# Forgetting attention: q and k split once for 128 partitions, their halves placed by on-chip transfers

## The chip, the cores and the metric

The kernel runs on one core of a Trainium2 chip. The metric is the device time of one execution in microseconds (us); the lower the better. The engines named below are TensorE (PE; PEld is its weight load), VectorE (DVE), ScalarE (ACT), GpSimd (POOL) and SyncE (SP). SP issues nearly all transfers, in the order of its program.

## The reference

A trunk of two layers over 512 tokens of width 1024. Each layer is half a SwiGLU, a mixer, and half a SwiGLU, each behind an RMSNorm. The mixer of layer 0 is forgetting attention (FoX), with 16 heads of 64 channels; that of layer 1 is a windowed attention, which the change doesn't touch. All of it is float32.

```python
def fox_mixer(x, w_in, b_f, w_o):
    proj = x @ w_in
    q, k, v, f_logit = jnp.split(proj, [D, 2 * D, 3 * D], axis=-1)
    log_f = jax.nn.log_sigmoid((f_logit + b_f).astype(F32))
    c = jnp.cumsum(log_f, axis=1).transpose(0, 2, 1)
    ...
        s = jnp.einsum('bhqd,bhkd->bhqk', qb, k, preferred_element_type=F32) * scale
        s = s + cb[..., None] - c[:, :, None, :]
        s = jnp.where(pb[:, None] >= k_pos[None, :], s, -jnp.inf)
        p = jax.nn.softmax(s, axis=-1)
        return jnp.einsum('bhqk,bhkd->bhqd', p.astype(v.dtype), v)
    ...
    return (o @ w_o).astype(x.dtype)
```

## The kernel before

**Precision.** Every float32 operand is held as two parts: hi, a rounded copy that ACT writes (`w_hi`, `u_hi`, `wide_hi`), and lo, the rest, that DVE writes by a subtraction (`w_lo`, `u_lo`, `wide_lo`). A product is three matmuls (hi hi, hi lo, lo hi; `products`, L426 to L434, so that nearly all of PE's rows carry L432).

**Weights.** They come in units of 512 KB. SP loads a unit into one of four `raw` slots (`load`, L304 to L307), once the unit four places earlier is split, by the semaphore `w_ready`. ACT and DVE split it (`step`: L993 and L1396) into one of two slots, and PE uses it.

**The heads of FoX.** A loop over t = 0 to 16, written out in the program of each engine, runs the heads; the heads 2j and 2j + 1 are the pair j and come from one projection of 128 rows for q and one for k. In step t, PE computes the scores of head t and the value products of head t - 1, and fills in between with the projection for the next pair (q of pair j + 1 when t = 2j, k when t = 2j + 1). Its order within a step is a list (L824 to L835): two pieces of the filling projection, the scores of the last row block (128 x 512, the first of L778's), one piece, the scores of the next block, one piece, a transposition of the probabilities of head t - 1 (L790), and so on. `("v", 2)` is the value product for the third key block; it waits until DVE has `pt_lo(2)`.

**Placing q and k.** The projection of a pair holds the even head in partitions 0 to 63 and the odd one in 64 to 127. DVE scales it into `scaled` (`project_scaled`, L1628 for q, L1631 for k). A score matmul contracts over 128 partitions: 64 of one part of q beside 64 of the other part, so that hi and lo meet in one matmul. So each half (`own`) is written at three places of `wide_hi` and `wide_lo`, 64 partitions at a time, at the columns `FOX_Q_AT` and `FOX_K_AT`. For q these are hi in the head's own partitions, hi once more in the partitions `beside`, and lo in its own partitions of `wide_lo`. In the kernel before, the rounded copies are ACT's (`project_hi`, L1158; `project_copy`, L1167) and the rests are DVE's (`project_lo`, L1639), two instructions of 64 x 512 for each. Where the place for lo is `wide_hi[beside]`, as for k, the second copy goes to `wide_lo[own]`.

**Order in a step t < 14.** ACT: `pt_hi(0)`, two exponentials, `pt_hi(1)`, two exponentials (L1230), `project_hi`, `pt_hi(2)`, `pt_hi(3)`, `project_copy`, the output's hi (L1259), `step`. DVE: two maxima, `pt_lo(0)`, two maxima, `project_scaled`, `pt_lo(1)`, `pt_lo(2)`, `pt_lo(3)` (L1681), `project_lo`, the scaling of the probabilities (L1712, L1716), the output's lo (L1723), `step`. `pt_hi` and `pt_lo` (L1224, L1681) split the transposed probabilities for the value products. PE waits for q and k before the scores of every head:

```python
                                pe.wait_ge(qk_copied, 2 * j + 2)
                                pe.wait_ge(qk_ready, 2 * j + 2)
```

Of the kernel before, what the change touches and what calls it, by code (L numbers as in the profile page):

```python
# [10 lines left out]
ALU = mybir.AluOpType  # L11
# [18 lines left out]
RAW = 4  # L30
# [44 lines left out]
def build(nc, x, gains, ffn_in, ffn_out, mix_w, fox_b, swa_bq, swa_bk, swa_bv, sinks, y):  # L75
    ctx = ExitStack()
    with ctx:
# [14 lines left out]

        FOX_Q_AT = [[9216, 9216], [9728, 10240]]
        FOX_K_AT = [10752, 11264]
        raw = sb("raw", [P, RAW, UNIT])
        w_hi = sb("w_hi", [P, SPLIT, UNIT], F32R)
        w_lo = sb("w_lo", [P, SPLIT, UNIT], F32R)
# [86 lines left out]
        qk_scaled = sem("qk_scaled")  # L184
        qk_hi_ready = sem("qk_hi_ready")
        qk_copied = sem("qk_copied")
        qk_ready = sem("qk_ready")
        scored = sem("scored")
        nmax_ready = sem("nmax_ready")
# [97 lines left out]
        @block.sync  # L287
        def _(sp):
            def load_x(g):

                sp.dma_start(x_piece(g), x.rearrange("(t p) d -> p t d", p=P)[:, :, 2 * g * P:2 * (g + 1) * P])\
                  .then_inc(x_loaded[g], 16)

            def load_small():

                sp.dma_start(bf[:, :], fox_b).then_inc(small_loaded, 16)
                sp.dma_start(bq[:, :], swa_bq).then_inc(small_loaded, 16)
                sp.dma_start(bk[:, :], swa_bk).then_inc(small_loaded, 16)
                sp.dma_start(bv[:, :], swa_bv).then_inc(small_loaded, 16)
                for par in range(2):  # L300
                    sp.dma_start(sink[64 * par:64 * par + 64, :], sinks[par:par + 1, :].to_broadcast([64, PAIRS]))\
                      .then_inc(small_loaded, 16)

            def load(slot, src, cols, wait=None):  # L304
                if wait is not None:
                    sp.wait_ge(w_ready, wait)
                sp.dma_start(raw[:, slot, 0:cols], src).then_inc(raw_loaded[slot], 16)  # L307

            def load_ffn(f):
                base = FFN_BASE[f]  # L310

                def load_in(i):
                    for r in range(IN_UNITS):
                        load((base + r) % RAW, ffn_in[f, i, r], UNIT, base + 4 * i + r - RAW + 1)

                def load_first():

                    x_tokens = x.rearrange("(t p) d -> p t d", p=P)
                    sp.dma_start(raw[:, 0, 0:512], ffn_in[0, 0, 0][:, 0:512]).then_inc(raw_begun, 16)
                    sp.dma_start(x_piece(0)[:, :, 0:P], x_tokens[:, :, 0:P]).then_inc(x_begun, 16)  # L320
                    sp.dma_start(raw[:, 0, 512:UNIT], ffn_in[0, 0, 0][:, 512:UNIT]).then_inc(raw_loaded[0], 16)
                    sp.dma_start(x_piece(0)[:, :, P:2 * P], x_tokens[:, :, P:2 * P]).then_inc(x_loaded[0], 16)
                    for n in range(1, IN_UNITS):
                        load(n, ffn_in[0, 0, FIRST_ORDER[n]], UNIT)
                        load_x(n)
                    load_small()

                if f == 0:
                    load_first()
                else:  # L330
                    load_in(0)
                with sp.Fori(1, IN_BODIES) as i:
                    load_in(i)
                out = base + IN_BODIES * IN_UNITS
                with sp.Fori(0, (KB // 2) * len(OUT_KBS) // RAW) as i:
                    for r in range(RAW):
                        load((out + r) % RAW, ffn_out[f, i, r], OUT_COLS, out + 4 * i + r - RAW + 1)

            def load_mixer(base, first, units):
                for n in range(units):  # L340
                    load((base + n) % RAW, mix_w[first + n], UNIT, base + n - RAW + 1)

            load_ffn(0)
            load_mixer(FOX_BASE, 0, FOX_UNITS)
            load_ffn(1)
            load_ffn(2)
            load_mixer(SWA_BASE, FOX_UNITS, SWA_UNITS)
            load_ffn(3)
            for t in range(TB):
                for half_d in range(2):  # L350
                    sp.wait_ge((y_scaled_dve, y_scaled_act)[half_d], t + 1)
                    sp.dma_start(y[t * P:(t + 1) * P, half_d * 512:(half_d + 1) * 512],
                                 raw[:, t, half_d * 512:(half_d + 1) * 512]).then_inc(y_stored, 16)
            sp.wait_ge(y_stored, 16 * 2 * TB)
# [70 lines left out]
        def _(pe):  # L425
# [305 lines left out]
            def fox(nn):  # L731
# [90 lines left out]
                for t in range(HEADS + 1):  # L822
# [17 lines left out]
                    for s in steps:  # L840
                        if s == "f":
                            if fillers in allowed:
                                next(fill, None)
                            fillers += 1
                        elif s[0] == "s":
                            if s[1] == 3:
                                if t == 0:
                                    pe.wait_ge(decay_placed, 1)
                                    pe.wait_ge(v_ready, TB + 1)
                                pe.wait_ge(picked, t + 1)  # L850
                                pe.wait_ge(qk_copied, 2 * j + 2)
                                pe.wait_ge(qk_ready, 2 * j + 2)
                            if t:
                                pe.wait_ge(expd, TB * t)
                            score(t, s[1])
                        elif s[0] == "t":
                            turn(t - 1, s[1])
                        else:
                            value(t - 1, s[1])
# [126 lines left out]
        def _(act):  # L986
# [162 lines left out]
            def step(n):  # L1149
                split_next(n + 1, n, 0, 0)  # L1150

            def project_hi(count, j, is_q):

                act.wait_ge(qk_scaled, count)
                for par in range(2):
                    own = slice(64 * par, 64 * par + 64)
                    at = FOX_Q_AT[par][j % 2] if is_q else FOX_K_AT[par]
                    last = act.activation(wide_hi[own, at:at + SEQ], scaled[own, :], ACT.Copy)  # L1158
                last.then_inc(qk_hi_ready, 1)

            def project_copy(j, is_q):

                for par in range(2):
                    own = slice(64 * par, 64 * par + 64)
                    at = FOX_Q_AT[par][j % 2] if is_q else FOX_K_AT[par]
                    to = wide_hi[beside(par), at:at + SEQ] if is_q else wide_lo[own, at:at + SEQ]
                    last = act.activation(to, scaled[own, :], ACT.Copy)  # L1167
                last.then_inc(qk_copied, 1)

            def fox(nn):  # L1170
                n = FOX_BASE
# [5 lines left out]
                for k in range(1, V_UNITS):  # L1177
# [27 lines left out]
                    if k == 4:  # L1205
                        for m in range(2):
                            step(n)
                            n += 1
                            project_hi(m + 1, 0, m == 0)
                            project_copy(0, m == 0)  # L1210


                for t in range(HEADS + 1):
# [32 lines left out]
                        exp(0)  # L1246
                        exp(1)
                    if j + 1 < PAIRS:
                        act.wait_ge(scored, TB * (t + 1))
                        project_hi(t + 3, j + 1, b == 0)  # L1250
                    if t:
                        pt_hi(2)
                        pt_hi(3)
                    if j + 1 < PAIRS:
                        project_copy(j + 1, b == 0)
                    if t:
                        par, jo = (t - 1) % 2, (t - 1) // 2
                        act.wait_ge(pv_done, TB * t)
# [132 lines left out]
        def _(dve):  # L1391
# [212 lines left out]
            def fox(nn):  # L1604
# [17 lines left out]
                def project_scaled(n, is_q, count):  # L1622
                    if count:
                        dve.wait_ge(qk_ready, count)
                        dve.wait_ge(qk_copied, count)
                    dve.wait_ge(unit_used, n + 1)
                    if is_q:
                        dve.scalar_tensor_tensor(out=scaled, in0=bank[0][:, :], scalar=QSCALE, in1=rstd_row[:, :],  # L1628
# [1 line left out]
                    else:  # L1630
                        dve.tensor_tensor(scaled, bank[1][:, :], rstd_row[:, :], ALU.mult).then_inc(qk_scaled, 1)  # L1631

                def project_lo(count, j, is_q):
                    dve.wait_ge(qk_hi_ready, count)
                    for par in range(2):
                        own = slice(64 * par, 64 * par + 64)
                        at = FOX_Q_AT[par][j % 2] if is_q else FOX_K_AT[par]
                        to = wide_lo[own, at:at + SEQ] if is_q else wide_hi[beside(par), at:at + SEQ]
                        last = dve.tensor_tensor(to, scaled[own, :], f32(wide_hi[own, at:at + SEQ]), ALU.subtract)  # L1639
                    last.then_inc(qk_ready, 1)  # L1640

                for k in range(1, V_UNITS):
                    step(n)
# [21 lines left out]
                    if k == 4:  # L1665
                        for m in range(2):
                            step(n)
                            project_scaled(n, m == 0, m)
                            n += 1
                            project_lo(m + 1, 0, m == 0)  # L1670

                for t in range(HEADS + 1):
                    j = t // 2
# [28 lines left out]
                        project_scaled(n, b == 0, t + 2)  # L1702
                    if t:
                        pt_lo(1)
                        pt_lo(2)
                        pt_lo(3)
                    if j + 1 < PAIRS:
                        project_lo(t + 3, j + 1, b == 0)
                    if t < HEADS:

                        dve.wait_ge(expd, TB * (t + 1))
# [223 lines left out]
```

## Time and profile before

| what | value |
|---|---|
| device time, median of 3 runs | 1889.77 us (1886.86 to 1890.77) |
| device time of the profiled execution | 1891.8 us |
| its span | 1890.0 us |
| the heads' loop of FoX, from the first score on | 440.3 to about 606 us of the span |
| one step t of the loop, t = 2 to 13 | 10.2 us |

The span runs from the first instruction's start to the last one's end, so 1.8 us of the profiled execution lie around it. Times of single instructions below are from that execution. An instruction's row gives its start in us from the span's start and its length; a row with "xN" merges N instructions that follow each other.

### The profile page before, as it was taken

What the parts mean: (1) busy time and instruction counts of PE and PEld (TensorE: products, weight loads), DVE (VectorE), ACT (ScalarE), POOL (GpSimd) and SP (SyncE); (2) the same over time, 40 slices, a digit from 0 to 9 for tenths busy, and PEclk for the clock granted to TensorE, in tenths of its full rate; (3) what the DMA queues carried; (4) which work ended last, traced back from release to release, by engine and by line L of the source; (5) the groups of instructions that cost most, each with busy time, mean ns of one, the idle gap of its engine ahead of it and who ended that gap; (6) DMA issues with size and microseconds to landing.
All of it is one profiled execution on the core that took longest, in us unless ns stands there. A gap on an engine that the chain in (4) does not pass through costs nothing.

```text
span 1890.0 us, 24133 instructions
## 1 busy us (share of the span) xinstructions
PE 1864.4 (99%) x8779; PEld 1534.4 (81%) x8779; DVE 927.0 (49%) x1336; ACT 718.7 (38%) x1177; POOL 24.5 (1%) x44
## 2 busy tenths in 40 slices
PE   9999999999998999999999999999999999999998
PEld 6888888877776888888888888888887788888888
DVE  5444434356886544444334444433478644444332
ACT  4223223246775423222333322323378432322332
POOL 1000000000000000000000000000000000000000
PEclk9999999999999999999999999999998999999999
DMA  4222223321111222222333222223311122222332
GB/s 158 99 100 94 92 87 105 121 97 65 52 56 41 99 95 100 90 98 86 102 112 105 95 100 94 89 96 105 117 56 57 68 100 89 99 100 84 97 102 86
DMA packets 55881, 174.36 MB, mean 92 GB/s; under 512 B 6672, under 2 KB 9232, under 8 KB 55824
## 3 DMA queue, kind: packets, MB, share of 16 engines
q1 hardware_dynamic: 55680, 173.57, 27.0%
q8 instruction: 36, 0.59, 0.1%
q14 instruction: 21, 0.17, 0.0%
q10 hardware_dynamic: 144, 0.03, 0.0%
HBM read 171.48 MB, written 2.10 MB: 92 GB/s over the span
## 4 chain that ended last, share of the span: by engine, by line
PE 95%; ACT 2%; DVE 1%; issue 1%; DMA 0%; POOL 0%; SPq 0%; DVEq 0%; POOLq 0%; ACTq 0%
PE bank L432 90%; PE bank L778 1%; PE bank L790 1%; ACT scratch L1322 1%; PE bank L888 0%; ACT wide_hi L1278 0%; ACT wide_hi L1270 0%; DMA scratch<-x_dram 0%; PE bank L458 0%; PE bank L492 0%; ACT w_hi L993 0%; PE bank L495 0%; PE bank L501 0%; DVE w_lo L1396 0%; PE bank L902 0%
## 5 line engine op out<-in xcount | busy, mean ns | idle before, releaser
L1396 DVE TENSOR_TENSOR w_lo<-raw,w_hi 128x1024 fp32r<-128x1024 f32 (+1 forms) x343 | 392.4, 1144 | 821.1 <-ACT w_hi L993 819.9
L993 ACT ACTIVATE w_hi<-raw 128x1024 fp32r<-128x1024 f32 (+1 forms) x343 | 341.3, 995 | 846.4 <-PE bank L432 843.9
L432 PE MATMUL bank<-u_hi,w_hi 128*128 128x512 f32 (+1 forms) x1592 | 630.7, 396 | 0.3 <-DVE w_lo L1396 0.3
L432 PE MATMUL bank<-u_hi,w_lo 128*128 128x512 f32 (+1 forms) x1592 | 620.7, 390 | 0.0
L432 PE MATMUL bank<-u_lo,w_hi 128*128 128x512 f32 (+1 forms) x1592 | 620.5, 390 | 0.0
L432 PEld LDWEIGHTS bank<-u_hi,w_lo 128*128 128x128 f32 (+1 forms) x1592 | 298.4, 187 | 63.8
L432 PEld LDWEIGHTS bank<-u_hi,w_hi 128*128 128x128 f32 (+1 forms) x1592 | 298.7, 188 | 61.1 <-issue 1.1
L432 PEld LDWEIGHTS bank<-u_lo,w_hi 128*128 128x128 f32 (+1 forms) x1592 | 298.7, 188 | 59.4 <-issue 1.0
L432 PE MATMUL bank<-wide_hi,w_hi 128*128 128x512 f32 (+1 forms) x816 | 317.0, 388 | 0.7 <-issue 0.4
L432 PE MATMUL bank<-wide_lo,w_hi 128*128 128x512 f32 (+1 forms) x816 | 315.3, 386 | 0.0
L432 PE MATMUL bank<-wide_hi,w_lo 128*128 128x512 f32 (+1 forms) x816 | 315.1, 386 | 0.0
L432 PEld LDWEIGHTS bank<-wide_hi,w_hi 128*128 128x128 f32 x816 | 153.7, 188 | 32.9 <-issue 1.3
L432 PEld LDWEIGHTS bank<-wide_hi,w_lo 128*128 128x128 f32 x816 | 153.7, 188 | 31.0
L432 PEld LDWEIGHTS bank<-wide_lo,w_hi 128*128 128x128 f32 x816 | 153.7, 188 | 30.0
L1083 ACT ACTIVATE wide_hi<-scratch 128x512 f32 (+1 forms) x88 | 54.4, 633 | 139.9 <-DVE scratch L1511 139.9
L1515 DVE TENSOR_TENSOR wide_lo<-scratch,wide_hi 128x512 f32 (+1 forms) x88 | 57.0, 690 | 12.9 <-ACT wide_hi L1083 12.5
L1500 DVE TENSOR_TENSOR scratch<-bank,rstd_row 128x512 f32<-128x512 f32 x88 | 56.4, 682 | 1.5 <-PE bank L501 1.5
L1511 DVE TENSOR_TENSOR scratch<-scratch 128x512 f32<-128x512 f32 x88 | 56.5, 683 | 0.0
L1505 DVE TENSOR_TENSOR scratch<-bank,rstd_row 128x512 f32<-128x512 f32 x88 | 56.4, 682 | 0.0
L1077 ACT ACTIVATE scratch<-scratch 128x512 f32<-128x512 f32 x88 | 50.3, 616 | 1.8 <-DVE scratch L1500 1.6
L432 PE MATMUL bank<-wide_hi 128*64 128x128 f32 (+3 forms) x128 | 35.1, 287 | 12.6 <-DVE wide_lo L1809 5.1
L1681 DVE TENSOR_TENSOR wide_lo<-bank,wide_hi 128x512 fp32r<-128x512 f32 (+1 forms) x64 | 29.8, 484 | 29.1 <-ACT wide_hi L1224 29.1
(186 smaller groups left out, 1292.3 us busy)
## 6 DMA issues: line engine op xcount, KB each, us to landing
raw<-ffn_in_dram SPq DMA_DIRECT2D x175, 512.0 KB, 3.2
raw<-ffn_out_dram SPq DMA_DIRECT2D x128, 384.0 KB, 2.9
raw<-mix_w_dram SPq DMA_DIRECT2D x51, 512.0 KB, 3.2
y_dram<-raw SPq DMA_DIRECT2D x8, 256.0 KB, 2.7
scratch<-x_dram SPq DMA_DIRECT2D x2, 512.0 KB, 8.7
raw<-ffn_in_dram SPq DMA_DIRECT2D x2, 256.0 KB, 3.5
scratch<-x_dram SPq DMA_DIRECT2D x2, 256.0 KB, 4.7
sq<-x_dram SPq DMA_DIRECT2D x1, 512.0 KB, 10.6
```

Source lines behind the costliest of these rows:

```text
L432: mm = pe.matmul(out, a, b, start=first and k == 0, stop=last and k == n - 1)
L778: pe.matmul(out, part[:, q_at:q_at + P], part[:, k_at:k_at + nk], start=k == 0, stop=False)
L790: mm = pe.transpose(bank[5 + at % 2][:, k * P:(k + 1) * P], prob[t % 2][:, a:a + P], ident[:, :])
L993: act.activation(w_hi[:, slot, 0:cols], raw[:, (base + r) % RAW, 0:cols], ACT.Copy)\
L1077: act.activation(silu_buf[:, c * SEQ:(c + 1) * SEQ], g_scaled_buf[:, c * SEQ:(c + 1) * SEQ], ACT.Silu)\
L1083: act.activation(dyn(wide_hi, 2 * SEQ * i + c * SEQ), up_buf[:, c * SEQ:(c + 1) * SEQ], ACT.Copy)\
L1396: dve.tensor_tensor(w_lo[:, s, 0:cols], raw[:, r, 0:cols], f32(w_hi[:, s, 0:cols]), ALU.subtract).then_inc(w_ready, 1)
L1500: dve.tensor_tensor(g_scaled_buf[:, c * SEQ:(c + 1) * SEQ], bank[c][:, :], rstd_row[:, :], ALU.mult).then_inc(gate_scaled, 1)
L1505: dve.tensor_tensor(up_buf[:, c * SEQ:(c + 1) * SEQ], bank[2 + c][:, :], rstd_row[:, :], ALU.mult).then_inc(up_scaled, 1)
L1511: dve.tensor_tensor(up, up, silu_buf[:, c * SEQ:(c + 1) * SEQ], ALU.mult)\
L1515: dve.tensor_tensor(dyn(wide_lo, 2 * SEQ * i + c * SEQ), up_buf[:, c * SEQ:(c + 1) * SEQ], f32(dyn(wide_hi, 2 * SEQ * i + c * SEQ)), ALU.s ...
L1681: dve.tensor_tensor(wide_lo[:, a:a + cols], bank[5 + at % 2][:, 0:cols], f32(wide_hi[:, a:a + cols]), ALU.subtract).then_inc(pt_ready, 1)
```

## The change

For the pairs j = 1 to 7 (14 halves of work, t = 0 to 13), ACT rounds the whole of `scaled` in one instruction of 128 x 512 into a staging block of 512 columns of `wide_hi` (`FOX_STAGE_AT`), and DVE writes the rest into the same columns of `wide_lo` in one. The second copies of ACT are gone. In their place SP issues six transfers from the staging block to the places in `wide_hi` and `wide_lo`, 64 partitions x 512 columns or 128 KB each: four of hi as soon as hi is there, two of lo after lo. They stand in SP's program ahead of the load of unit 17 + t. PE waits for these transfers at the first score of a pair, ACT for those of the step before ahead of overwriting the staging block. DVE's `project_lo` moves from behind `pt_lo(3)` to ahead of `pt_lo(2)`. ACT's wait for the scores of head t (ahead of its `project_hi`) moves to SP. Pair 0 is placed as before.

```diff
+            def place_qk(t):
+
+                j, is_q = t // 2 + 1, t % 2 == 0
+                stage = slice(FOX_STAGE_AT, FOX_STAGE_AT + SEQ)
+                sp.wait_ge(qk_hi_ready, t + 3)
+                sp.wait_ge(scored, TB * (t + 1))
+                for par in range(2):
+                    own = slice(64 * par, 64 * par + 64)
+                    at = FOX_Q_AT[par][j % 2] if is_q else FOX_K_AT[par]
+                    for to in (wide_hi[own, at:at + SEQ],
+                               wide_hi[beside(par), at:at + SEQ] if is_q else wide_lo[own, at:at + SEQ]):
+                        sp.dma_start(f32(to), f32(wide_hi[own, stage])).then_inc(qk_moved, 16)
+                sp.wait_ge(qk_ready, t + 3)
+                for par in range(2):
+                    own = slice(64 * par, 64 * par + 64)
+                    at = FOX_Q_AT[par][j % 2] if is_q else FOX_K_AT[par]
+                    to = wide_lo[own, at:at + SEQ] if is_q else wide_hi[beside(par), at:at + SEQ]
+                    sp.dma_start(f32(to), f32(wide_lo[own, stage])).then_inc(qk_moved, 16)
+
+            def load_fox():
+
+                for u in range(FOX_UNITS):
+                    t = u - 17
+                    if 0 <= t < 2 * PAIRS - 2:
+                        place_qk(t)
+                    load((FOX_BASE + u) % RAW, mix_w[u], UNIT, FOX_BASE + u - RAW + 1)
...
-                                pe.wait_ge(qk_copied, 2 * j + 2)
-                                pe.wait_ge(qk_ready, 2 * j + 2)
+                                if j == 0:
+                                    pe.wait_ge(qk_copied, 2)
+                                    pe.wait_ge(qk_ready, 2)
+                                else:
+                                    pe.wait_ge(qk_moved, 96 * 2 * j)
...
+            def project_hi(t):
+
+                act.wait_ge(qk_scaled, t + 3)
+                if t:
+                    act.wait_ge(qk_moved, 96 * t)
+                act.activation(wide_hi[:, FOX_STAGE_AT:FOX_STAGE_AT + SEQ], scaled[:, :], ACT.Copy)\
+                   .then_inc(qk_hi_ready, 1)
...
                     if j + 1 < PAIRS:
-                        act.wait_ge(scored, TB * (t + 1))
-                        project_hi(t + 3, j + 1, b == 0)
+                        project_hi(t)
                     if t:
                         pt_hi(2)
                         pt_hi(3)
-                    if j + 1 < PAIRS:
-                        project_copy(j + 1, b == 0)
...
-                        dve.wait_ge(qk_copied, count)
+                        dve.wait_ge(qk_copied, min(count, 2))
...
+                def project_lo(t):
+                    stage = slice(FOX_STAGE_AT, FOX_STAGE_AT + SEQ)
+                    dve.wait_ge(qk_hi_ready, t + 3)
+                    dve.tensor_tensor(wide_lo[:, stage], scaled[:, :], f32(wide_hi[:, stage]), ALU.subtract)\
+                       .then_inc(qk_ready, 1)
...
                     if t:
                         pt_lo(1)
+                    if j + 1 < PAIRS:
+                        project_lo(t)
+                    if t:
                         pt_lo(2)
                         pt_lo(3)
-                    if j + 1 < PAIRS:
-                        project_lo(t + 3, j + 1, b == 0)
```

## Rows read from the trace of the kernel before

**Rows 1.** The page's busy times over the span.
```profile
PE 1864.4 (99%) x8779; PEld 1534.4 (81%) x8779; DVE 927.0 (49%) x1336; ACT 718.7 (38%) x1177; POOL 24.5 (1%) x44
```
**Rows 2.** Stretches: us, busy us of PE, PEld, DVE, ACT, POOL, clock, DMA.
```profile
440.00:572.00 132.00, 132.00 (x744) 102.35 (x743) 109.27 (x233) 100.28 (x231) 8.58 (x14) 1.00 0.15 53
572.00:606.40 34.40, 29.52 (x170) 22.08 (x169) 23.62 (x52) 18.55 (x49) 0.00 (x0) 1.00 0.14 47
```
**Rows 3.** All waits in 440 to 572 us: total, times, longest.
```profile
PEld bank L432 <- DVE wide_lo L1681: 3.6, 12, 0.4
```
**Rows 4.** PE's waits in 572 to 606.4 us.
```profile
PE bank L432 <- DVE wide_lo L1681: 4.6, 7, 1.3
```
**Rows 5.** Timeline of ACT in step t = 7: start, length.
```profile
514.85 1.27 ACT L1158 ACTIVATE wide_hi<-scratch 64x512 fp32r<-64x512 f32 x2
516.15 0.64 ACT L1224 ACTIVATE wide_hi<-bank 128x256 fp32r<-128x256 f32 x2
```
**Rows 6.** Timeline of DVE in step t = 7; the bracket is the idle time before.
```profile
516.57 0.62 DVE L1681 TENSOR_TENSOR wide_lo<-bank,wide_hi 128x256 fp32r<-128x256 f32 x2 [1.58 <-ACT wide_hi L1224]
517.22 1.39 DVE L1639 TENSOR_TENSOR wide_hi<-scratch,wide_hi 64x512 fp32r<-64x512 f32 x2
```
**Rows 7.** Timeline of PE at the end of step 7; the last opens step 8's scores.
```profile
517.05 0.33 PE L432 MATMUL bank<-wide_hi 128*64 128x256 f32 x1
...
519.08 0.40 PE L778 MATMUL bank<-wide_hi 128*128 128x512 f32 x1
```
**Rows 8.** Timeline of step 1, all engines, up to step 2's first score.
```profile
453.56 1.27 ACT L1158 ACTIVATE wide_hi<-scratch 64x512 fp32r<-64x512 f32 x2
...
457.76 0.39 PE L778 MATMUL bank<-wide_hi 128*128 128x512 f32 x1
```
**Rows 9.** Timeline of step 13, all engines, up to step 14's first score.
```profile
576.18 1.27 ACT L1158 ACTIVATE wide_hi<-scratch 64x512 fp32r<-64x512 f32 x2
...
577.89 0.62 DVE L1681 TENSOR_TENSOR wide_lo<-bank,wide_hi 128x256 fp32r<-128x256 f32 x2 [1.57 <-ACT wide_hi L1224]
...
578.37 0.33 PE L432 MATMUL bank<-wide_hi 128*64 128x256 f32 x1 [1.15 <-DVE wide_lo L1681]
...
580.38 0.40 PE L778 MATMUL bank<-wide_hi 128*128 128x512 f32 x1
```
**Rows 10.** The page's costly groups, of the FFN: busy, mean ns.
```profile
L1083 ACT ACTIVATE wide_hi<-scratch 128x512 f32 (+1 forms) x88 | 54.4, 633 | 139.9 <-DVE scratch L1511 139.9
L1515 DVE TENSOR_TENSOR wide_lo<-scratch,wide_hi 128x512 f32 (+1 forms) x88 | 57.0, 690 | 12.9 <-ACT wide_hi L1083 12.5
```
**Rows 11.** SP's waits in 440 to 606 us.
```profile
SPq L307 <- DVE w_lo L1396: 157.4, 15, 18.4
```
**Rows 12.** Timeline of SP at the program's start, nine issues back to back.
```profile
0.74 0.40 SPq L319 DMA_DIRECT2D raw<-ffn_in_dram  x1
...
4.82 1.08 SPq L307 DMA_DIRECT2D raw<-ffn_in_dram  x1
```
**Rows 13.** The fifth of eight output stores: issue ns, start, us to landing.
```profile
L352 SPq DMA_DIRECT2D y_dram<-raw x1: 333/333/333, 1885.5 to 1885.5; - x1
...
DMA to landing us min/median/max: 2.0/2.0/2.0
```
**Rows 14.** The last output store: issue ns, start.
```profile
L352 SPq DMA_DIRECT2D y_dram<-raw x1: 450/450/450, 1886.9 to 1886.9; - x1
```
**Rows 15.** Transfers in 1865 to 1890 us: packets, MB, share of 16 engines.
```profile
q1 hardware_dynamic: 1152, 2.10, 22.5%
...
y_dram<-raw SPq DMA_DIRECT2D x8, 256.0 KB, 2.7
```
**Rows 16.** Transfers in 440 to 606 us, the same columns; issues: KB, us to landing.
```profile
q1 hardware_dynamic: 2304, 8.39, 14.2%
...
raw<-mix_w_dram SPq DMA_DIRECT2D x15, 512.0 KB, 3.2
```
**Rows 17.** The page's transfers: KB each, median us to landing.
```profile
raw<-ffn_out_dram SPq DMA_DIRECT2D x128, 384.0 KB, 2.9
```

## What the change should do to the time: the prediction

> **What bounds the kernel now.** I read the page's busy times first. PE is busy for 1864.4 of 1890 us, DVE for half of the span and ACT for 38% [rows 1]. Time can therefore be won only where PE waits, and relief for ACT or DVE counts only there. The view of stretches then splits the loop of heads. From 440 to 572 us PE is busy without a hole, 132.00 of 132.00, at full clock. From 572 to 606.4 us it is busy for 29.52 of 34.40 [rows 2]. The view of waits agrees: before 572 us it names no wait of PE itself, only 12 late weight loads, 3.6 us in all, behind DVE's `pt_lo` [rows 3]. A late weight load is mostly hidden behind the matmul still running. After 572 us PE waits seven times for `pt_lo`, 4.6 us in all [rows 4]. The changed work ends with step 13, and of those waits only step 13's stand behind it.
>
> Third, I followed one step in the timelines, to see when q and k are ready and when PE asks for them. In step 7, ACT begins to round k at 514.85, and PE opens the next pair's scores at 519.08 [rows 5, 7]. Step 1 has 453.56 and 457.76, step 13 has 576.18 and 580.38 [rows 8, 9]. The distance is 4.20 to 4.23 us each time. In the kernel before, DVE ends the last piece of k at 517.22 + 1.39 = 518.61 [rows 6], 0.47 us ahead of PE. So the placing of k is the one thing here with hardly any spare time. For q there is a whole step more: it is made in an even step and used two steps later.
>
> **What the change removes.** In each of 14 steps ACT runs one rounding of 128 x 512 in place of four of 64 x 512, and DVE one subtraction in place of two. The time doesn't depend on the partitions: two roundings of 64 x 512 take 1.27 us [rows 5], one of 128 x 512 takes 0.63; two subtractions take 1.39 [rows 6], one 0.69 [rows 10]. ACT thus sheds 3 x 0.63 = 1.9 us of a step and DVE 0.7. From 440 to 572 us this is worth nothing, since PE covers it with its own matmuls; the cover is the whole of PE's 10.2 us step. The bound for a gain there is the 3.6 us of late weight loads; I take nothing, because PE shows no wait.
>
> **What it moves.** `pt_hi(2)` comes 0.64 us earlier on ACT. On DVE `project_lo` (0.69) now stands ahead of `pt_lo(2)`. In step 7 hi is ready at 514.85 + 0.63 = 515.48, `project_lo` runs to 516.19, and `pt_lo(2)` begins there instead of at 516.57 [rows 6], 0.38 earlier. In step 13 the same sum gives 576.81, 577.51, and a start 0.38 earlier than 577.89. There PE did stand still for 1.15 us for it, so this gives 0.37 us back [rows 9]. The tail's other waits stay.
>
> **What it adds.** Six transfers of 128 KB per step, each step's on SP's queue, and a wait of PE for all six at the first score of a pair. That wait decides at seven places, t = 2, 4 .. 14, behind the k of the odd steps 1 to 13. The time needed from "hi ready" has four terms.
>
> (a) SP's and PE's wake behind a semaphore: 0.08 us together, an estimate. PE went on at 578.37, 0.48 after `pt_lo(2)` began at 577.89 [rows 9], and of the 0.62 us that this subtraction (128 x 256) and the next (128 x 128) take, the first should have some 0.4.
>
> (b) Five issue gaps until the sixth transfer is issued. One issue alone takes 0.333 [rows 13]. Back to back, the fifth to eighth stores began at 1885.5 and 1886.9, 0.47 apart [rows 13, 14], and nine issues at the start took (4.82 - 0.74) / 8 = 0.51 each [rows 12]. I take 0.47, so 2.35 us; bounds 5 x 0.38 = 1.9 and 5 x 0.51 = 2.55. The lo transfers don't wait longer than this: lo is ready 0.7 us after hi, while the first four issues take 1.9.
>
> (c) The landing of the sixth. No row of before shows an on-chip transfer. A load of 512 KB lands after 3.2 us and keeps the 16 engines busy for 14.2% of 166 us / 15 = 1.57 [rows 16], so 1.63 are fixed. An output store of 256 KB, issued on an idle queue, lands after 2.0 [rows 13] and is busy for 22.5% of 25 us / 8 = 0.70 [rows 15], so 1.3 are fixed. 128 KB should be busy for 0.35, and land after 1.65 by the store, 1.98 by the load, and 2.3 by the straight line through the loads of 512 and 384 KB (3.2 and 2.9) [rows 16, 17]. I take 2.0, nearest to the load, whose target is on-chip memory too.
>
> (d) Queueing: none, since 0.35 busy is less than the 0.47 gap.
>
> That is 0.08 + 2.35 + 2.0 = 4.43 us from "hi ready". PE asks 3.59 us after it (519.08 - 515.48 = 3.60; 3.57 in step 1), so PE waits 0.84 us at six places: 5.0. In step 13 PE comes 0.37 earlier, and the balance is 4.43 - 3.57 = 0.86 more than before. The sum is +5.9 us.
>
> The Trainium skill ("DMA: Bandwidth & Descriptors", Anatomy of one DMA) puts the fixed part at about 2.0 us, mostly the receipt from the target, with HBM the slowest target. The store's row, 1.3 us fixed with HBM as its target, is below that. By the page's formula a transfer of 128 KB takes 2.3 us, and the sum would be about +8.
>
> **Behind the waiting instructions.** Behind PE's wait stands all of PE's work, so a wait there is paid in full; PE has no hole later in the step to take it back. On SP the load of unit 17 + t stands behind the six transfers. It waits anyway for the split at the end of step t (157.4 us of waits in 15 times [rows 11]), which is later than the sixth issue, so it isn't delayed. ACT's new wait (for the transfers of the step before) is met at 515.48 + 4.43 - 10.2 = 509.7, five us before ACT asks.
>
> **The rivals.**
>
> *In time.* The transfers land within the margin and PE waits little or not at all. For it: the bounds 1.9 and 1.65 give 3.63 us against 3.59, a sum of +0.3. Against: back-to-back issues never ran at 0.38 for five in a row. It decides at a need of 4.13 us or less: 6 x 0.54 + 0.56 = 3.8 there, and down to -0.4 (step 13's gain alone). This is the case in which the kernel does not become slower.
>
> *Twice the service time.* A transfer of 64 partitions keeps the engines busy twice as long, 0.70 us for 128 KB, and the six queue up. The last lands 1.3 + 6 x 0.70 = 5.5 after "hi ready", with the wakes 5.58, so PE waits 1.99 us six times, and 2.0 more in step 13: +14. For it: no row shows a 64-partition transfer. Against: the loads and stores shown differ in row length, and their rates agree (512 KB in 1.57, 256 KB in 0.70). The Trainium skill ("SBUF — State Buffer", Door 1: the DMA port swizzle) says that 64 partitions reach 8 of the 16 ports and measured 196 GB/s instead of 328 for them. That is the mechanism of this rival, and no row here bears it out or refutes it.
>
> *Relief counts after all.* All of the 3.6 us of late weight loads goes, with step 13's 0.37, and the transfers are in time: -4.0 us. For it: `pt_lo(2)` does come 0.38 earlier in every step. Against: PE's timeline has no hole that would close.
>
> That the change doesn't do what it says isn't a case here; the instructions leave ACT and DVE in any case.
>
> **How the numbers follow.** I give 0.50 to PE waiting 0.54 to 1.4 us at seven places, 0.31 to "in time", 0.15 to "twice the service time" and 0.04 to "relief". The likeliest is +5.9 us, with a range of its own of +3.8 to +9.4 (a need of 4.13 to 4.93, the latter from 2.55 + 2.3 + 0.08, so 6 x 1.34 + 1.36). On the median of the runs, 1889.8, that is 1895.7; the profiled execution, 1891.8, is 2.0 us above that median, and would become 1897.7. The range for 8 in 10 takes "in time" down to -0.2 and "twice" up to its +14: 1889.6 to 1903.8. About 0.2%, 3.8 us, is what a measurement can tell from no change. Slower by more than that are the first case and "twice", 0.65; within it "in time", 0.31; faster, 0.04.
>
> **What the profile after would show.** Right: L432's waits before 572 us stay at none for `pt_lo`, and the first L778 of an even head waits about 0.8 us for transfers, seven times, so that even steps take 11.0 us and odd ones 10.2; six issues in a row at 0.43 to 0.47 us on SP; 128 KB landing after about 2 us; ACT's and DVE's busy time down by 27 and 10 us; step 13's wait for `pt_lo(2)` down from 1.15 to about 0.8. Wrong: landings that grow from the first to the sixth transfer (they queue, "twice"); no wait at the first L778 ("in time"); or a wait elsewhere, such as for a unit of weights whose load stands behind the transfers on SP, which would put the loss in another place.

## The result, and the profile after

| | before | after |
|---|---|---|
| device time, median | 1888.82 us (4 runs) | 1910.61 us (1908.55 to 1914.17, 4 runs) |
| profiled execution, its span | 1891.8, 1890.0 us | 1908.55, 1906.8 us |

The kernel became slower by 21.8 us, a ratio of 1.0118 [1.0104, 1.0133]. The forecast had the sign and the place, at +5.9 us; the time lies beyond its range.

The page's busy times of the kernel after. ACT is relieved by 28.7 us and DVE by 6.4, against [rows 1]; 27 and 10 were expected (DVE's rests shed 9.4, but its `pt_lo` and its maxima took 2.0 longer). PE is busy 4.7 us longer, though its matmuls are the same in number: some of them ran at a lower clock, as shown below.

```profile
PE 1869.1 (98%) x8779; PEld 1536.0 (81%) x8779; DVE 920.6 (48%) x1322; ACT 690.0 (36%) x1135; POOL 24.5 (1%) x44
```

PE's waits from 430 to 625 us (total, times, longest). Before, the only waits of PE in this stage were those for `pt_lo` [rows 4].

```profile
PE bank L807 <- issue: 14.4, 7, 2.9
PE bank L461 <- DVE wide_lo L1724: 4.2, 7, 1.3
```

L807 is the first score of a pair (L778 before). It waits seven times, as the prediction said of this place: 1.84 or 1.85 us at t = 2 to 10, 2.92 at t = 12, 2.23 at t = 14. "Issue" means that the view found no releaser for it; the matmul's only new condition is the transfers, and in the filled kernel below the view names them.

One such wait, in the timeline of all engines for step 3 (start, length).

```profile
472.65 0.66 ACT L1207 ACTIVATE wide_hi<-scratch 128x512 fp32r<-128x512 f32 x1
473.33 0.46 SPq L356 DMA_DIRECT2D wide_hi<-wide_hi  x1
473.34 0.69 DVE L1682 TENSOR_TENSOR wide_lo<-scratch,wide_hi 128x512 fp32r<-128x512 f32 x1 [0.57 <-ACT wide_hi L1207]
473.84 0.60 SPq L356 DMA_DIRECT2D wide_lo<-wide_hi  x1
474.48 0.60 SPq L356 DMA_DIRECT2D wide_hi<-wide_hi  x1
475.12 0.60 SPq L356 DMA_DIRECT2D wide_lo<-wide_hi  x1
475.76 1.25 SPq L362 DMA_DIRECT2D wide_hi<-wide_lo  x2
476.59 0.40 PE L461 MATMUL bank<-u_hi,w_lo 128*128 128x512 f32 x1
478.41 0.33 SPq L309 DMA_DIRECT2D raw<-mix_w_dram  x1
478.83 0.47 PE L807 MATMUL bank<-wide_hi 128*128 128x512 f32 x1 [1.84 <-issue]
```

ACT has hi ready at 472.65 + 0.66 = 473.31, and SP issues 0.02 later. The issues then begin 0.51, 0.64, 0.64, 0.64 and 0.64 us apart, so that the sixth begins at 476.40. PE goes on at 478.83, 2.43 after that. From "hi ready" to PE's score are 5.52 us. PE would have gone on at 478.83 - 1.84 = 476.99, 3.68 after "hi ready". The load of weights (L309) stands behind it all at 478.41, after a wait for the split that it had before too [rows 11].

The page's row for transfers of the first kind (count, KB each, median us to landing; its other three rows have the same KB and landing):

```profile
wide_hi<-wide_hi SPq DMA_DIRECT2D x42, 128.0 KB, 2.3
```

The view of the DMA queues in 473.3 to 478.4 us (packets, MB, share of the 16 engines):

```profile
q1 hardware_dynamic: 479, 0.79, 67.1%
```

67.1% of 5.1 us over six transfers is 0.57 us of engine time for each, less than the gap of 0.64. They don't queue: in this step the landing is 2.2 us for the first and 2.3 to 2.4 for each of the five after it, without growing.

The waits are not the whole loss. From head 0's first score to head 15's, the loop takes 173.86 us against 150.14 before, 23.7 more, of which the waits are 14.4. The view of stretches shows the rest (length, busy us of PE, PEld, DVE, ACT, POOL, granted clock, DMA share, GB/s).

```profile
456.00:479.70 23.70, 21.38 (x120) 16.56 (x121) 16.15 (x35) 11.35 (x30) 1.22 (x2) 1.00 0.45 114
479.70:483.20 3.50, 3.50 (x12) 2.59 (x11) 1.25 (x2) 0.00 (x0) 0.00 (x0) 0.51 0.38 132
483.20:503.60 20.40, 18.55 (x107) 14.43 (x106) 14.87 (x32) 11.36 (x30) 1.22 (x2) 1.00 0.43 106
503.60:507.10 3.50, 3.50 (x12) 2.54 (x12) 1.25 (x2) 0.00 (x0) 0.00 (x0) 0.51 0.36 138
```

At 479.70, 0.87 us behind the wait shown above, PE's granted clock falls to half (1.2 GHz) for 3.4 us. It does so six times in this loop, at 479.7, 503.6, 527.5, 551.4, 575.3 and 599.2, each time at a wait at L807: four times 0.8 to 0.9 us behind its end, and twice, at t = 12 and 14, in its last 0.2 to 0.4 us. The wait at t = 2 brought no fall. The stretch and the matmul of t = 12:

```profile
575.30:578.80 3.50, 3.16 (x9) 2.09 (x10) 0.69 (x1) 0.00 (x0) 0.00 (x0) 0.51 0.41 142
...
575.64 0.76 PE L807 MATMUL bank<-wide_hi 128*128 128x512 f32 x1 [2.92 <-issue]
```

From the first score of an even head to that of the next, a step with a fall takes 11.80 us instead of 10.20 at the first four places, 1.6 us more, and 1.4 and 1.5 us more at t = 12 and 14: some 9.4 in all. Before, the clock was 1.00 in the whole loop [rows 2]. So 14.4 + 9.4 = 23.8, less 0.4 us by which PE's waits for `pt_lo` are shorter in the loop. That leaves 0.3 us of the 23.7 without a name.

The two profiled executions differ by only 16.8 us, since they also differ in two places that the change doesn't touch: before, the windowed attention ran 10.2 us at half clock (from 1423.5 and 1454.3 us on), after it did not; and the first score came at 437.11 us instead of 440.26.

### The profile page after: what moved, and what is told of

It is laid out like the page before. It is cut to its first block, busy times and chain, and to the rows that moved or that the text cites. A ratio compares the mean times of both kernels' runs of the same rounds, so it can differ in the third digit from the quotient of the medians.

```text
span 1906.8 us, 24160 instructions
## 1 busy us (share of the span) xinstructions
PE 1869.1 (98%) x8779; PEld 1536.0 (81%) x8779; DVE 920.6 (48%) x1322; ACT 690.0 (36%) x1135; POOL 24.5 (1%) x44
## 4 chain that ended last, share of the span: by engine, by line
PE 94%; ACT 2%; issue 1%; DVE 1%; DMA 0%; POOL 0%; SPq 0%; DVEq 0%; POOLq 0%; ACTq 0%
PE bank L461 90%; PE bank L807 1%; PE bank L819 1%; ACT scratch L1359 0%; PE bank L920 0%; ACT wide_hi L1315 0%; ACT wide_hi L1307 0%; PE bank L487 0%; ACT w_hi L1025 0%; PE bank L524 0%; PE bank L521 0%; PE bank L530 0%; PE bank L808 0%; DMA scratch<-x_dram 0%; PE bank L934 0%
## 5 line engine op out<-in xcount | busy, mean ns | idle before, releaser
L1264 ACT ACTIVATE wide_hi<-bank 128x512 fp32r<-128x512 f32 (+1 forms) x64 | 28.4, 446 | 84.0 <-PE bank L819 83.9
```

The costliest lines, as they stand in the source:

```text
L1264: act.activation(wide_hi[:, a:a + cols], bank[5 + at % 2][:, 0:cols], ACT.Copy)\
```

## The experiments

Each kernel is the one after with the edit shown, unless the text says otherwise; its time is compared with the kernel before on the same chip.

**Only q by transfers.** For odd t, k is split and placed by ACT and DVE as before.

```diff
-                    if 0 <= t < 2 * PAIRS - 2:
+                    if 0 <= t < 2 * PAIRS - 2 and t % 2 == 0:
                         place_qk(t)
...
```

> Only q goes by transfers; k is placed by ACT and DVE as before. Theory 'late k': the whole loss comes from PE asking for k's transfers about 1.8 us before they have landed, at seven places, and from the stretches at half clock that follow those waits. q has a step of 10 us to spare, so no first score of a pair waits, the clock stays whole in the heads' loop, and the time is that of the kernel before within 2 us (-1 to +2). Rival 'the transfers themselves': they disturb PE's operands, the loads or SP's queue whoever waits for them; half of them are left, so about half of the 21.8 us stays, 8 to 12 us over before.

Measured: 1886.99 us against 1888.04, 0.9996 [0.9987, 1.0005]. PE's waits from 430 to 625 us are those of before; no first score waits, and the clock stays at 1.00 in the loop.

```profile
PE bank L461 <- DVE wide_lo L1748: 5.0, 8, 1.3
```

So the whole loss is k's. The relief of ACT and DVE in every second step, with 42 transfers on SP's queue, is worth nothing that the times can tell: in the trace the loop from head 0's first score to head 15's takes 149.37 us, 0.8 less than before.

**k with two transfers.** As in the kernel above, k's own hi and lo are written in place by ACT and DVE; only the second copy of hi is transferred.

```diff
+            def copy_k(t):
+                sp.wait_ge(qk_hi_ready, t + 3)
+                for par in range(2):
+                    own, at = slice(64 * par, 64 * par + 64), FOX_K_AT[par]
+                    sp.dma_start(f32(wide_lo[own, at:at + SEQ]), f32(wide_hi[own, at:at + SEQ])).then_inc(qk_moved, 16)
...
-                        place_qk(t)
+                        if t % 2 == 0:
+                            place_qk(t)
+                        else:
+                            copy_k(t)
...
```

> q by six transfers as in the changed kernel; k's own hi and lo written in place by ACT and DVE as before, and only its second copy of hi by two transfers, issued when the second rounding of 64x512 has ended. Theory 'late k by issue gaps': the need from the end of the first rounding is 0.63 + 0.02 + 0.51 + 2.33 + 0.06 = 3.55 us against the 3.6 that PE gives, so PE waits 0 to 0.1 us per pair and the time is that of before within 2 us. Rival 'any transfer of k is too late': PE waits about as in the changed kernel and the time is 10 to 20 us over before.

Measured: 1889.66 us against 1888.61, 1.0007 [0.9998, 1.0016], and no wait at a first score. With one issue gap in the chain instead of five, k's transfers are in time, though without much to spare: in the view of waits the weight loads of these seven scores are late by 1.8 us together, which PE doesn't feel.

```profile
PE bank L471 <- DVE wide_lo L1755: 4.9, 8, 1.3
```

**The wait filled with matmuls.** PE computes eight matmuls of 128 x 512, which nothing uses, ahead of each wait for the transfers. The bank that they write is overwritten afterwards.

```diff
+FILL = 8
...
+                                    if b == 0:
+                                        pe.wait_ge(expd, TB * t)
+                                        for _ in range(FILL):
+                                            pe.matmul(bank[FOX_BANK[3]][:, :], blk(u_hi, 0)[:, 0:P], blk(u_hi, 0),
+                                                      start=True, stop=True)
                                     pe.wait_ge(qk_moved, 96 * 2 * j)
```

> The changed kernel with eight more 512-column matmuls (1.9 us, results unused) in PE's program ahead of the wait at the first score of pairs 1 to 7, so that PE works while the transfers land. Theory 'idle PE drops the clock': the waits of 1.84 us are filled, the six stretches of 3.4 us at half clock are gone, and the time falls by about 10 us against the changed kernel (1900 to 1902 us), 11 to 13 us over before. Rival 'the half clock has another source': the stretches stay and the time stays within 2 us of the changed kernel's 1910.6.

Measured: 1901.36 us against 1888.04, 1.0072 [1.0055, 1.0088]. The loss is 13.3 us, 8.5 less than that of the kernel after (21.8). PE's wait for the transfers from 430 to 625 us:

```profile
PE bank L808 <- DMA wide_hi<-wide_lo: 0.4, 1, 0.4
```

The loop as one stretch, with the granted clock in the last but two column:

```profile
437.00:625.00 188.00, 183.12 (x1006) 141.98 (x1005) 130.54 (x275) 93.76 (x244) 8.58 (x14) 1.00 0.39 105
```

PE's timeline from step 3 to step 4:

```profile
477.57 1.98 PE L888 MATMUL bank<-u_hi 128*128 128x512 f32 x8
479.51 0.50 PE L808 MATMUL bank<-wide_hi 128*128 128x512 f32 x1
```

The transfers come no sooner: the extra matmuls hold up PE by 1.94 us, as the wait did. But the clock is 1.00 over the whole loop, and what comes back, 8.5 us, is about what the six stretches at half clock cost (9.4 in the one trace). The transfers are the same in both kernels. So the fall of the clock comes from PE standing still at L807, and is a loss beside the wait.

**PE asks later.** PE does four pieces of the filling projection, not two, ahead of the first score of an even head.

```diff
+LATER = 4
...
-                    steps = ["f", "f"]
+                    steps = ["f"] * (LATER if t % 2 == 0 and 0 < t < HEADS else 2)
```

> The changed kernel with two of PE's eight filling pieces moved ahead of the first scores in the even steps t = 2 to 14, so that PE asks for the transfers about 1.4 us later; same work. Theory 'late k': the waits fall from 1.84 to about 0.45 us, no stretch at half clock follows them, and the time is 2 to 5 us over before. Rival 'the transfers themselves': the order on PE makes no difference, and the time stays near 1910 us.

Measured: 1897.76 us against 1888.04, 1.0054 [1.0038, 1.0069], 9.7 us more than before where 2 to 5 were expected. PE's waits from 430 to 625 us:

```profile
PE bank L462 <- DVE wide_lo L1725: 8.5, 13, 1.3
PE bank L808 <- issue: 5.0, 7, 1.7
```

The waits at the first score fell to 0.46 to 0.49 us at five places (1.72 and 0.87 at the others), and the clock did not fall in the loop. The part that missed is the first row: PE now waits 0.75 to 0.77 us for `pt_lo(2)` in each even step from 2 to 12, which it didn't before, since the two pieces no longer stand where they covered it. Those waits grew from 4.9 to 8.5 us in all. With 5.0 that explains 8.6 of the 9.7 us.

**The price of a transfer by its shape.** From the kernel before: SP issues six, four or two transfers in a row into memory that nothing reads, one shape for two steps each, and waits for them before the next; PE doesn't wait for any.

```diff
+PROBES = [(64, 512, 0), (128, 512, 0), (64, 512, 1), (128, 512, 1), (64, 256, 0), (128, 256, 0), (32, 512, 0)]
...
+                for k, a in places:
+                    sp.dma_start(blocks[k][a:a + p, 0:c], mix_w[k, a:a + p, 0:c] if src else rstd_row[a:a + p, 0:c])\
+                      .then_inc(probed, 16)
...
```

> The kernel before with transfers into unused memory on SP's queue in each of 14 steps, which nobody but SP waits for, two steps of each kind: 64x512 on chip (6), 128x512 on chip (4), 64x512 from HBM (4), 128x512 from HBM (2), 64x256 on chip (6), 128x256 on chip (4), 32x512 on chip (6). Theory 'late k': PE waits for none, and the time is that of before within 2 us. Rival 'the transfers themselves': 5 to 20 us slower. For the size of the terms: the changed kernel's issues stand 0.64 us apart where the prediction took 0.47. If the issue takes time by rows, 128x512 takes longer than 64x512 and 32x512 less; if by bytes, 64x256 takes half of 64x512; if on-chip sources are the reason, the transfers from HBM stand 0.47 apart or less.

Measured: 1887.88 us against 1888.04, 1.0 [0.9991, 1.001], so the transfers alone cost nothing that the times can tell. The rows are of the issues into `spare` in one step each (count, then the shortest, median and longest issue in ns): on-chip 64 x 512, 128 x 512, 64 x 256 and 32 x 512, and from HBM 64 x 512 and 128 x 512.

```profile
L357 SPq DMA_DIRECT2D spare<-rstd_row x4: 462/597/598, 452.5 to 454.3; - x4
...
L357 SPq DMA_DIRECT2D spare<-rstd_row x2: 482/542/603, 462.7 to 463.2; - x2
...
L357 SPq DMA_DIRECT2D spare<-rstd_row x4: 493/596/597, 523.9 to 525.7; - x4
...
L357 SPq DMA_DIRECT2D spare<-rstd_row x4: 588/590/592, 564.7 to 566.6; - x4
...
L357 SPq DMA_DIRECT2D spare<-mix_w_dram x4: 465/596/599, 493.3 to 495.1; - x4
...
L357 SPq DMA_DIRECT2D spare<-mix_w_dram x2: 328/381/434, 513.7 to 514.1; - x2
```

An issue behind another takes 0.59 to 0.62 us for every on-chip shape, from 32 x 512 to 128 x 512, and 0.60 for 64 rows from HBM. Of these shapes only the 128 x 512 load from HBM has the 0.33 that the prediction read off a store of as many rows [rows 13], and 0.43 behind another. The size is not what sets the issue.

The share of the 16 engines for six on-chip transfers of 64 x 512, four of 128 x 512, and six of 64 x 256 (packets, MB, share; the stretches are 5.2, 4.8 and 5.2 us long):

```profile
q1 hardware_dynamic: 480, 0.79, 66.0%
...
q1 hardware_dynamic: 568, 1.03, 58.4%
...
q1 hardware_dynamic: 480, 0.39, 31.7%
```

That is 5.2 x 0.660 / 6 = 0.57 us for 128 KB on 64 partitions, 4.8 x 0.584 / 4 = 0.70 for 256 KB on 128, and 0.27 for 64 KB on 64. So half the partitions don't halve the time: 230 GB/s against 374. The Trainium skill ("SBUF — State Buffer", Door 1: the DMA port swizzle) says that 64 partitions reach half of the ports; its 196 against 328 GB/s, for transfers of 1 MiB, has nearly the same ratio (0.60, here 0.61), and the trace agrees. The landings were 2.3 us for 64 x 512 and 2.0 for 64 x 256.

**Two queues.** ACT issues the two transfers of lo, behind its `pt_hi(3)`, and SP only the four of hi.

```diff
-                sp.wait_ge(qk_ready, t + 3)
...
-                    sp.dma_start(f32(to), f32(wide_lo[own, stage])).then_inc(qk_moved, 16)
+            def place_lo(t):
...
+                act.wait_ge(qk_ready, t + 3)
...
+                    act.dma_start(f32(to), f32(wide_lo[own, stage])).then_inc(qk_moved, 16)
```

> The changed kernel with the two transfers of lo issued by ACT (behind pt_hi(3)) instead of SP. Theory 'late k by issue gaps': an on-chip issue takes 0.60 + 0.04 us whatever its size and a transfer lands 2.33 after its issue began, so six in a row need 0.02 + 0.51 + 4 x 0.64 + 2.33 + 0.06 = 5.5 us from 'hi ready' against PE's 3.6. With four on SP the need is 0.02 + 0.51 + 2 x 0.64 + 2.33 + 0.06 = 4.2, and ACT's two land at about the same time, so PE waits some 0.6 us at seven places in place of 1.84, 4 us in all, no half clock follows, and the time is 3 to 6 us over before. Rival 'the landing grows with what is in flight': two queues change nothing, and the time stays near 1910 us.

Measured: 1902.97 us against 1888.61, 1.0079 [1.0063, 1.0095]. This missed: PE still waits 1.59 to 1.77 us at five places, 2.14 at t = 12 and 2.04 at t = 14; the clock fell once in the loop, at the last of these. The timeline of step 3:

```profile
472.36 0.46 SPq L356 DMA_DIRECT2D wide_hi<-wide_hi  x1
...
473.44 1.14 ACTq L1206 DMA_DIRECT2D wide_hi<-wide_lo  x2
...
474.14 0.72 SPq L356 DMA_DIRECT2D wide_lo<-wide_hi  x1
...
477.64 0.47 PE L801 MATMUL bank<-wide_hi 128*128 128x512 f32 x1 [1.63 <-issue]
```

The last issue now begins 1.78 us behind the first, not 3.07, but PE goes on 3.50 us after it, not 2.43. Six transfers of 0.57 us are 3.4 us of engine time. They are asked for in 1.8 us, so they wait for one another, and the landings of SP's four now grow within the step (shortest, median and longest):

```profile
DMA to landing us min/median/max: 2.2/2.7/3.4
```

The Trainium skill ("DMA: Bandwidth & Descriptors", Issuing engines are not separate DMA queues) says that a second issuing engine saves only issue time; the rows agree.

**Half the size, one queue.** Each transfer moves only 256 of the 512 columns; the other half of q and k is not placed, so the scores are those of incomplete operands.

```diff
-                stage = slice(FOX_STAGE_AT, FOX_STAGE_AT + SEQ)
+                stage = slice(FOX_STAGE_AT, FOX_STAGE_AT + SEQ // 2)
...
```

> The changed kernel with transfers of 64x256 in place of 64x512, still six per step on SP: the other half of q's and k's columns is not placed, so the scores of pairs 1 to 7 use old data there. It parts the two limits that stand close together, the issue gap (0.64 us per on-chip transfer, whatever its size) and the time the engines need for one (0.57 us for 64x512, about half for 64x256). If the issue gap sets the end, the need is 0.02 + 0.51 + 4 x 0.64 + 2.03 + 0.06 = 5.2 us, PE waits about 1.6 us at seven places, and the time is 11 us over before, or up to 20 with stretches at half clock. If the engines' time sets it, the need falls to about 3.9 us, PE waits 0.3, and the time is 2 us over before.

Measured: 1902.28 us against 1887.72, 1.0075 [1.0058, 1.0092]. Half of the engine time changes the wait only from 1.84 to 1.52 us at five places, by the shorter landing (2.0 for 2.3). The issues set the end. The clock fell twice in the loop, not at these five but behind the waits of 2.17 and 1.89 us at t = 12 and 14; the waits of 11.7 us, 0.4 less of those for `pt_lo`, and 2 x 1.6 make 14.5 us of the measured 14.6. PE's waits from 430 to 625 us:

```profile
PE bank L807 <- issue: 11.7, 7, 2.2
```

**Half the size, two queues.** Both edits together, with the same half of the operands left out.

> As e7_half_size (half of the columns not placed), with the two transfers of lo issued by ACT as in e3_two_queues. In e3 the second queue brought little, PE still waited 1.6 us. If that was the engines' time (six times 0.57 us on shared engines), then with half the size two queues do help: the need is 0.02 + 0.51 + 2 x 0.64 + 2.03 + 0.06 = 3.9 us, PE waits about 0.3 us, and the time is 1 to 4 us over before. If two queues share the issuing as well, PE waits about as in e7_half_size.

Measured: 1892.41 us against 1887.72, 1.0026 [1.0016, 1.0035], 4.7 us more than before. The waits are 0.40 to 0.66 us at six places and 1.36 at t = 12, and the clock did not fall in the loop.

```profile
PE bank L801 <- issue: 4.4, 7, 1.4
```

With 0.27 us each, the six no longer hold one another up, and the second queue gives nearly what it was expected to give (0.3 us). So in the two-queue kernel at full size the shared engines were the limit, and in the kernel after it was the issues.

No version here is faster than the kernel before; the first two equal it.

## Why the prediction was wrong in size

**Right.** PE is the bound, and the one place with no time to spare is the placing of k, at seven first scores: only k's transfers cost anything (first experiment), and with a shorter chain they cost nothing (second). ACT's and DVE's relief is worth nothing that the times can tell. The loads behind the transfers on SP were not delayed. The earlier `pt_lo(2)` shortened step 13's wait from 1.15 us [rows 9] to 0.74, as forecast, and PE asked that much sooner at t = 14, where it waited 2.23 and not 1.84.

```profile
595.00 0.33 PE L461 MATMUL bank<-wide_hi 128*64 128x256 f32 x1 [0.74 <-DVE wide_lo L1724]
```

**Term (b), five issue gaps, was mis-sized.** It took 0.47 us for each, from rows of stores and of loads [rows 12 to 14]; 0.51 and four times 0.64 were measured, 3.07 us for 2.35. Its upper bound, 0.51 for each, was itself too low, since it came from other transfers: the row that was nearest in time was not the nearest in kind.

**Term (c), the landing, was mis-sized.** 2.33 us instead of 2.0. The straight line through the loads [rows 16, 17] had it at 2.3 and was set aside as the bound. The estimate by the load was also low because it divides by 15 issues a stretch whose 8.39 MB are 16 units [rows 16]: with 16 it is 2.1. Together with 0.04 more in the wakes of term (a), and counted from the end of a rounding that took 0.66 us here and not the 0.63 of [rows 10], the need was 5.52 us and not 4.43, PE asked after 3.68 and not 3.6, and the wait was 1.84 and not 0.84. Seven of these would be 12.9; the measured 14.4 includes the 0.4 us more at t = 14 and 1.1 us at t = 12, where one issue took 1.67 us:

```profile
569.57 1.67 SPq L356 DMA_DIRECT2D wide_lo<-wide_hi  x1
```

Beside it, in 569.4 to 571.3 us, stands a packet of another queue (packets, MB, share):

```profile
q8 instruction: 1, 0.02, 4.5%
```

In the traces of all these kernels every issue of the loop that took over 1 us begins within 0.4 us of the start of such a packet. That it holds up the issue is not shown.

**Term (d) stood, on a wrong number.** The engine time is 0.57 us, not 0.35 [rows 15], but still below the issue gap, which was larger too. Of the rival "twice the service time", 0.57 against 0.70 is nearer than the forecast's 0.35, and its wait of 1.99 us is near 1.84, yet its mechanism was not what set the end: the landings don't grow, and halving the engine time left 1.52 us of the wait. It becomes the limit only with two queues, where they do grow.

**The step that failed outright** is "a wait there is paid in full". It is paid with more: at six of the seven waits PE's clock fell to 1.2 GHz for 3.4 us, some 1.6 us each and 9.4 together. No term of the sum held this. The filled wait shows it: the same delay without the standstill gives back 8.5 us. With terms (b) and (c) at their measured size and no fall of the clock, the sum would have been about +13; the filled kernel has +13.3.

**Open.** Why some waits brought the fall and others did not. In the profiled executions of all these kernels eleven waits at a first score lasted 1.84 us or more, and nine of them brought it; those without are the 1.84 us at t = 2 in the kernel after and the 2.14 us with two queues. None of the 25 shorter ones, up to 1.77 us, did. That is what these traces hold, and no more: no run varied the length of the wait alone. The scores behind the two longest waits with two queues (no fall, fall) and at half size (a fall at each):

```profile
566.81 0.47 PE L801 MATMUL bank<-wide_hi 128*128 128x512 f32 x1 [2.14 <-issue]
...
588.97 0.77 PE L801 MATMUL bank<-wide_hi 128*128 128x512 f32 x1 [2.04 <-issue]
...
569.23 0.48 PE L807 MATMUL bank<-wide_hi 128*128 128x512 f32 x1 [2.17 <-issue]
...
592.83 0.47 PE L807 MATMUL bank<-wide_hi 128*128 128x512 f32 x1 [1.89 <-issue]
```

The profiled execution of the two-queue kernel is also shorter than its median, so other executions may have had more falls. Why one issue in step 11 takes over 1 us in five of these kernels was not settled either, nor why an on-chip issue takes 0.60 us.

## What to carry to other kernels

Where PE is never idle, work taken off ACT or DVE is worth nothing, and a chain of transfers put in its place is paid for wherever its result was wanted with little to spare: count the issues one behind another at the price of the same kind of transfer, then the landing. Move the operand that has a whole step of time, not the one that has half a microsecond. And price a new wait of PE at more than its length until the granted clock behind it has been looked at; where it couldn't be avoided here, matmuls in the gap kept the clock up.

## What the runs showed of the hardware

- An issue behind another on SP took about 0.60 us for all on-chip shapes and 64-row loads, and 0.33 to 0.43 for 128 x 512 loads from HBM. On ACT's queue two in a row took 1.14.
- 128 KB on 64 partitions cost the DMA engines 0.57 us, 256 KB on 128 partitions 0.70.
- Two queues asked for six transfers of 128 KB on 64 partitions within 1.8 us: the landing grew from 2.2 to 3.4 us. From one queue, 0.64 us apart, it stayed at 2.2 to 2.4.
- At six of seven standstills of PE of 1.84 us or more, some 24 us apart, the granted clock fell from 1.00 to 0.51 (2.4 to 1.2 GHz), for 3.4 us each time. With matmuls in the gap it stayed at 1.00.
